# A two-layer hybrid decoder trunk on eight cores: a table that moves the items of the recurrence's preparation within the instruction order

### What is the reference?

```python
# x: (4, 2048, 2048) float32, DEPTH = 2, RWKV: 8 heads of 64
def rwkv7_mixer(z, w0, w_up, a0, a_up, k_k, k_a, r_k, ln_w, ln_b):
    r, k, v, wd, ad = split(z)                      # 512, 512, 512, 64, 64 columns
    w_log = -jax.nn.softplus(-(w0 + jnp.tanh(wd) @ w_up)) - 0.5
    decay = jnp.exp(-jnp.exp(w_log))
    a = jax.nn.sigmoid(a0 + ad @ a_up)
    kk = heads(k * k_k)
    kk = kk / jnp.maximum(jnp.sqrt(jnp.sum(kk * kk, axis=-1, keepdims=True)), 1e-12)
    k = k * (1.0 + (a - 1.0) * k_a)
    ...
    _, y = lax.scan(step, S0, (r, decay, k, v, -kk, kk * a))
    ...

def hybrid_layer(x, ...):
    h = rms_norm(x, pre_w)
    za, zb, zc, zd, gate = jnp.split(h @ w_in, SPLITS, axis=-1)
    ya = rwkv7_mixer(token_shift(za, mu), ...)
    yb = swa_sink_attention(zb, sinks)
    yc = pool_mixer(zc, pool_w, pool_scale)
    yd = spatial_gating(zd, ...)
    y = jnp.concatenate([ya, yb, yc, yd], axis=-1) * jax.nn.silu(gate)
    return x + rms_norm(y @ w_out, post_w)
```

### What was edited?

A table `MOVES` holds a number for every item of the kinds `lo`, `pt` and `pp`, in the order of the list, nine, 36 and 180 of them. The number shifts the item by so many half chunks, later if positive; a mark `<` or `>` puts it to the front or the back of the items of its place. All other kinds of item keep theirs. The work and the semaphores between producers and consumers are the same; the assignment of banks in the ring of three follows the new order, and so does the choice of ScalarE's table loads.

```diff
--- before.py
+++ after.py
@@ -312,6 +312,29 @@
     if is_shift(_u, _g, _c):
         RING[_u, _g, _c] = len(RINGC)
         RINGC.append((_u, _g, _c))
+
+
+MOVES = {
+    "lo": "5 -2 -1 1 0 2 -1< 0 -2",
+    "pt": "-1>> 0 1<< 1 -1 0> 3 2 -1 0 3> 5 1 1 0> 7 0 1<< 1 0 -4 -3 3< 5 -2 -2 -3 0 0 1 1 2 -7 -7 0> 0",
+    "pp": "0 0 0 1<< 0 1 0> 0 -1 0 1 0 0 0>> 0 0 -1 0 -1 -1 -3 -1 -1 0 -1 -2 -1 -1< 0 0 0 0 0 0 0 0 0 0 -1> 0 0 0 2 0 0<< 0 0 "
+          "0<< 1 0 0 0>> 0 0 0 0 0 0 1 0 0 1<< 0 0 0 0 0 0<< -1 -1 0<< 0 0 0> 0 -1 0 2 3 2 -1>> 0 -1 0 0 0 1 0 0 0 0 0 0 0 -1 -2 "
+          "0 0 0 0 -6 -1<< -2 0 1 0 0 -1 0 0 0 0 0 0 -1> 1 0 0 3 2 0 -1 0< 0 0 -1 1<< 0<< -2 -1 -2 0 -1 0 0 0 1 0 2 1>> 0 0 1 1 "
+          "1 1 1 1 3 2 1 2 2 1 0 0 1 2 1 0 -2 0 0 -1 -2 0< -1 0 -1 -2 -2< -1>> 0 0 0 0 0 -1 0 2",
+}
+
+
+def moved(items, last):
+
+    past = {}
+    out = []
+    for s, item in items:
+        k = past[item[0]] = past.get(item[0], -1) + 1
+        m = MOVES[item[0]].split()[k] if s >= 0 and item[0] in MOVES else "0"
+        if s < 0:
+            past[item[0]] -= 1
+        out.append((min(s, last) + int(m.strip("<>")), m.count(">") - m.count("<"), len(out), item))
+    return sorted(out, key=lambda x: x[:3])
 
 
 def schedule():
@@ -419,7 +442,10 @@
         for i in range(ntile(u)):
             for h in range(2):
                 put(pos[u, "O3", i] + 1 + h if u == NU - 1 else pos[u, "O3", ntile(u) - 1] + 1 + 3 * (2 * i + h), "fo", u, i, h)
-    seq = list(at.pop(-1, []))
+    last = sum(1 if short(u, g) else 2 for _, u, g, _ in CHUNKS) - 1
+    at = moved([(k, item) for k in sorted(at) for item in at[k]], last)
+    seq = [x[3] for x in at if x[0] < 0]
+    at = {k: [x[3] for x in run] for k, run in itertools.groupby((x for x in at if x[0] >= 0), key=lambda x: x[0])}
     t = 0
     for n, u, g, c in CHUNKS:
         seq.append(("ck", n, u, g, c, 0))
```

### Where does the old version spend its time?

One profiled execution on the slowest core, in us unless ns is written; L12 is line 12 of the kernel. 1 busy time (PEld: TensorE's weight loads), 2 busy tenths in 40 slices (PEclk: granted clock), 3 DMA queues, 4 the chain that ended last, 5 costly groups with the idle time before them and its releaser, 6 DMA issues.

```text
span 2189.5 us, 51762 instructions; the slowest of 8 cores (2162.9 to 2189.5 us)
## 1 busy us (share of the span) xinstructions
PE 1823.6 (83%) x19452; PEld 963.4 (44%) x19452; DVE 1101.2 (50%) x1940; ACT 991.0 (45%) x1766; POOL 561.3 (26%) x886
## 2 busy tenths in 40 slices
PE   4697897897878889878968898989689779799887
PEld 2244442453333445345523453445446556345433
DVE  2354564553255635555646555655534446564353
ACT  4453564332366533525665335354633454533451
POOL 2321323210123310313145205342431321310230
PEclk9899998998999999999989998999889889899999
DMA  9999949787856785684456855623754855273344
GB/s 229 208 213 229 184 118 218 152 189 176 235 134 210 162 178 142 196 229 129 140 143 154 184 149 153 210 93 117 199 196 156 275 190 167 86 268 111 103 172 164
DMA packets 92323, 381.12 MB, mean 174 GB/s; under 512 B 11648, under 2 KB 12288, under 8 KB 86144
## 3 DMA queue, kind: packets, MB, share of 16 engines
q1 hardware_dynamic: 69104, 256.55, 37.6%
q0 software_dynamic: 22976, 121.26, 27.8%
HBM read 397.29 MB, written 93.32 MB: 224 GB/s over the span
## 4 chain that ended last, share of the span: by engine, by line
PE 49%; ACT 12%; issue 12%; DMA 11%; DVE 9%; POOL 4%; SPq 1%; DVEq 0%; ACTq 0%; POOLq 0%
PE dense L775 24%; PE dense L770 10%; PE solve L801 7%; PE comm L801 3%; ACT L221 2%; PE dense L772 2%; DMA wsc_U<-sb_wbuf 2%; DMA sb_wsT_s<-wsT_p 2%; DMA sb_wbuf<-wsc_O 2%; DMA sb_xt<-x 2%; DVE sb_tp L1325 1%; POOL sb_tab L1739 1%; ACT sb_xn L1021 1%; PE comm L731 1%; DMA wsc_GC<-sb_wbuf 1%
## 5 line engine op out<-in xcount | busy, mean ns | idle before, releaser
L775 PE MATMUL dense<-sb_hT,sb_wbuf 128*128 128x512 bf16 (+3 forms) x4608 | 1016.7, 373 | 94.8 <-DVE sb_rk L1302 31.5
L775 PEld LDWEIGHTS dense<-sb_hT,sb_wbuf 128*128 128x128 bf16 x4608 | 437.8, 102 | 533.1 <-issue 179.0
L770 PE MATMUL dense<-sb_wbuf,sb_yT 128*128 128x512 bf16 x1408 | 332.8, 386 | 18.7 <-ACT dense L1092 5.4
L770 PEld LDWEIGHTS dense<-sb_wbuf,sb_yT 128*128 128x128 bf16 x1408 | 129.8, 99 | 171.6 <-issue 33.6
L801 PE MATMUL solve<-sb_PR 64*64 64x64 bf16 (+1 forms) x5632 | 150.7, 203 | 61.5 <-issue 32.5
L801 PEld LDWEIGHTS solve<-sb_PR 64*64 64x64 bf16 x5632 | 130.4, 111 | 128.3 <-issue 127.9
L1350 DVE TENSOR_TENSOR sb_PR<-solve,sb_cb 128x512 bf16<-128x512 f32 x256 | 164.0, 683 | 34.3 <-PE solve L801 33.9
L1092 ACT ACTIVATE dense<-dense 128x512 f32<-128x512 f32 x88 | 51.2, 582 | 256.4 <-DVE sb_hT L1308 252.8
L221 ACT ACT_TABLE_LOAD x122 | 156.5, 1283 | 3.2 <-PEq L461 1.1
L1703 POOL TENSOR_TENSOR sb_Hf<-sb_hs,sb_sC 128x256 f32<-128x256 f32 x64 | 44.4, 694 | 436.5 <-DVE sb_hs L1383 435.6
L1150 ACT CAST sb_PR<-solve 128x512 bf16<-128x512 f32 x160 | 93.8, 586 | 124.9 <-PE solve L801 117.7
(11 more groups left out here) (218 smaller groups left out, 2609.6 us busy)
## 6 DMA issues: line engine op xcount, KB each, us to landing
sb_wbuf<-wsc_O SPq DMA_DIRECT2D x80, 512.0 KB, 9.1
sb_wbuf<-wsc_A SPq DMA_DIRECT2D x76, 512.0 KB, 5.4
sb_wbuf<-w_in_p POOLq DMA_DIRECT2D x47, 512.0 KB, 15.4
wsc_O<-w_out_p POOLq DMA_DIRECT2D x32, 512.0 KB, 8.7
sb_wbuf<-wsc_C SPq DMA_DIRECT2D x20, 512.0 KB, 13.3
sb_xt<-x SPq DMA_DIRECT2D x9, 1024.0 KB, 7.5
sb_wbuf<-wsc_X SPq DMA_DIRECT2D x17, 512.0 KB, 4.9
sb_wbuf<-wsc_GA SPq DMA_DIRECT2D x16, 512.0 KB, 8.7
```

Of the source, the lines that this page charges most:

```text
L770: mm = e.matmul(P[:, :], lhsT=yT[:, k, c * 128:(c + 1) * 128], rhs=wide(k), start=s_, stop=t_)
L775: mm = e.matmul(P[:, 0:m], lhsT=wt[:, k, :], rhs=hh[:, k, tn - m:tn], start=s_, stop=t_)
```

### How long did it take before?

| | |
|---|---|
| median of 3 runs | 2200.21 us (2195.29 to 2208.05) |
| the profiled execution | 2191.0 us, span 2189.5 us |
| spans of the cores | 2162.9 to 2189.5 us |
| TensorE (PE) busy | 1823.6 us, 83% |
| VectorE (DVE) busy | 1101.2 us, 50% |
| ScalarE (ACT) busy | 991.0 us, 45% |
| GpSimd (POOL) busy | 561.3 us, 26% |
| granted TensorE clock, the profiled core | 0.937 of full |

### What was expected?

The prediction took TensorE to bound the kernel. Savings of 13 us from direct preparation waits and 4 us from shift waits, less 2 us given back, made 15 us off 2200.21: 2185 us, range 2162 to 2212.

### Did it help?

Change in run time: -1.3%.

The kernel after takes 2171.15 us (median, 2167.11 to 2178.54) against 2204.13 us before (2195.29 to 2209.01), four runs of each. The ratio is 0.9872 with a 95% interval of 0.9834 to 0.9909, so the change takes off 28 us (20 to 37). The profiled execution took 2167.11 us, its span on the slowest core 2165.6 us. In some executions the cores of one die show a lower granted clock and the time is some per cent longer; every ratio here compares the others.

The account below looks back on a forecast made before the run.

Parts of the forecast that it names:

- TensorE was the bound: Whole kernel: TensorE busy 83% of the span and carrying about half of the chain that ended last; ScalarE and VectorE half idle.
- Direct waits on the preparation: TensorE's waits before the squares' norm matmul, low-rank matmuls, transposes and lora tile: a quarter of 53.2 us goes, 13 us.
- Waits for VectorE's shift: Dense matmuls waiting 31.5 and 10.3 us for VectorE's shift, possibly behind a stuck preparation item: a tenth of 41.8 us goes, 4 us.
- What is given back: New waits in the recurrence that follows the preparation were expected to cost 2 us.
- Table loads: On ScalarE, 122 loads of 1283 ns, 2% of the chain: number changes by less than ten, most of that hidden.
- The way to a slower kernel: Exponentials and tanhs between gate and GELU chunks: twenty more loads, 26 us of ScalarE, about 18 us felt, 2218 us; slower 0.17.

### Why was the prediction right in direction, and where its sum was off?

**The cause.** The kernel became 28 us faster (ratio 0.9872, 0.9834 to 0.9909) because steps of the recurrence's preparation no longer stand in the engines' in-order streams behind work that they don't depend on, nor TensorE's small matmuls for it in front of dense work that was ready. Moving just two steps, the scan and exponentials of the second pair of heads in units 3 and 5, in front of the first output-norm item of the unit before made the kernel 17 us faster (9 to 25). In unit 5 the wait is plain: the scan stood on VectorE behind that item, which waited on GpSimd, which was issuing four weight loads of about 1 us each before a 0.6 us power; it began at 1331.5 us where it could have begun at 1326.7, and TensorE stood 5.5 us for what hangs on it. With all moves of the units 3 and 5, the two full units that follow a light one, the kernel was 15 us faster (8 to 22), and with only those of the light units 2, 4 and 6 it was 9 us faster, with an interval from 18 us to just past zero. That TensorE was the bound and that other engines are late only through their order, as the prediction had it, the traces bear out.

**Direct waits on the preparation.** The prediction expected a quarter of 53.2 us to go, 13 us. Over six cores 11.3 us went (54.4 to 43.1), near the forecast, but not evenly: the waits for a tanh that holds a bank fell from 28.6 to 8.9 us, counting both tiles that a tanh is written to, and the wait for the squares rose from 21.4 to 30.9 us. Such a saving is not yet time: with the low-rank items moved alone the tanh waits fell from 28.6 to 10.3 us, and the kernel's time moved by no measurable amount (ratio 0.9984, 0.9944 to 1.0023). A wait that goes from the list isn't a gain until the next instruction in that stream is ready.

**Waits for VectorE's shift.** A tenth of 41.8 us was expected to go, 4 us; the same two rows fell to 26.0 us on the slowest core, and over six cores from 39.5 to 27.1. Part of this is no gain: in the first 90 us of the kernel the wait for the shift fell from 16.1 to 1.5 us (six cores), and a wait of 10.5 us for the load of a small weight came in its place.

**What is given back: mis-sized by ten times.** The prediction set 2 us. All waits of TensorE together fell by only 3.6 us (344.1 to 340.5, six-core means), though those two kinds fell by 11.3 and 12.4 us, so some 20 us came back elsewhere. Three places stand out, and behind each stands a transfer. The wait for the small weight is the first. In unit 3 the recurrence waited 8.4 us (core 3) for a mask multiply that stood on VectorE behind a residual add, which waited 5.47 us for its load; before, the longest wait there was 3.6 us. In unit 7 the query group grew from 18.6 to 28.5 us behind a gain of 9.0 us in the three groups before it, since the query's eviction stood on ScalarE behind a norm that waited 12.06 us for its rows.

**What was missing: the busy time.** TensorE's busy time fell by 17.4 us (1821.4 to 1804.0, six-core means) with the same matmuls, beside 3.4 us less idle time. The busy time spent while the granted clock was at 0.5 (1.2 GHz) fell from 196 to 163 us; as an estimate, 33 us of work at half speed would take 16.5 us at full, nearly the 17.4 us. In the six other kernels the busy time fell by 2.8 to 14.0 us, each time within 2.8 us of half of what the time at 0.5 fell by. A stop costs twice: in unit 5's first gate group TensorE stood 5.5 us before, and the next 3.4 us ran eleven matmuls at 0.50, the following 7.3 us thirty-four at 0.97. The Trainium skill, "TensorE: Matmul & The Clock Gate", section "What's actually happening", has a hardware monitor set the clock ratio "based on how busy the PE has been recently". This trace agrees, with 0.50 right behind the stop and 0.97 further on. It is a reading of the traces: no kernel was run in which a stop goes and the clock stays.

**The number.** The prediction had 15 us from waits and no term for the busy time. The traces have 3.6 us from waits and 17.4 us from the busy time. The two errors have opposite signs, so it is partly luck that the 28 us measured lie as near to the 15 us, and inside the range of 2162 to 2212 us.

**Table loads.** Fewer than ten were expected to come or go: 122 became 120, 2.6 us of ScalarE. Their 2% of the chain stands on the page before among the lines (`ACT L221 2%`), not among the engines' shares. The way to a slower kernel, twenty more loads between the gate and GELU chunks, did not arise; the kernels with the old number of 122 include the one that was 17 us faster.

**What stays open.** The profiled cores' spans fell by 20.8 us in the mean of six, the timed slowest cores by 28 us. The rest isn't located. The pairs' steps moved alone, with the low-rank items left in place, gave two comparable runs of 2198.5 and 2193.5 us, no gain that shows, although the two steps alone gave 17 us; why the others cost so much by themselves was not followed. And the traces are of one execution each: the first two of the four groups of output chunks in unit 1's stretch took 40.8 us before and 45.9 after, which looks like a loss from the table, but 47.9 us in the kernel with the units 3 and 5 alone, whose order is the same as before up to there. So a difference of that size needs no move.

### What carries over to other kernels?

When every engine walks one list, look at who stands in front of a late step, on each engine, and what that one waits for in turn; a cheap item with a wait for another engine (here a residual add with a 0.6 us power behind four DMA issues) is the one to step over. Count a removed stop of TensorE with the half-speed matmuls behind it, and ask of each gain whether the next stage waits for a transfer that doesn't come earlier with it, as it did here in three places. Lay two traces against each other by work that doesn't move, and keep a stretch that no change can reach as a measure of what one execution varies by.

### What did the runs show of the hardware?

Two moves of 121 were worth 17 us, and the same wait could be taken out in two ways that don't add (unit 5's first gate group: 17.4 us with the one, 19.4 with the other, 15.9 with both, from 24.6).

A table load on ScalarE costs 1.3 us from the end of one function to the start of the next. ScalarE before, core 3, the timeline:

```profile
1335.30 0.80 ACT L1143 ACTIVATE sb_tp<-sb_pexp,sb_pcol 128x512 f32<-128x512 f32 x1
1336.12 1.28 ACT L221 ACT_TABLE_LOAD   x1
1337.41 0.60 ACT L1063 ACTIVATE sb_yT<-dense 128x512 bf16<-128x512 f32 x1
```

The function before ends at 1336.10, the one behind begins at 1337.41. On this core the gaps before and behind a load are 0.02 and 0.01 us (medians of all loads). The Trainium skill, "ScalarE: Activation LUTs", section "What ACT_TABLE_LOAD costs", has the same 1283 ns for the load and adds a drain of about 1380 ns, 2.66 us in all. The load agrees; the drain doesn't show here, and the measurement decides.
